# Down projections of a two-FFN layer: two ordinary units move ahead of the last two half products

## The chip, the cores and the metric

The kernel runs on one NeuronCore of a Trainium2 chip. The metric is the device time of one execution in microseconds (us); of several runs the median is given. Five engines work beside each other and meet at semaphores: TensorE (PE in the rows; PEld is its weight load), VectorE (DVE), ScalarE (ACT), GpSimd (POOL) and SyncE (SP), which issues most of the loads. Sixteen DMA engines move the data.

## The reference, cut to what matters

One decoder layer on 256 tokens of width 1024, in float32:

```
h = h + 1/2 * SwiGLU_a(RMSNorm(h))      # FFN 0: (silu(gate) * up) @ w_down, w_down is 2816 x 1024
h = h + mixer(RMSNorm(h))               # one input projection w_in, attention, w_out
h = h + 1/2 * SwiGLU_b(RMSNorm(h))      # FFN 1, same shapes
h = h + sigmoid(RMSNorm(h) @ W_pg) * (p @ W_pp)
out = RMSNorm(h)
```

The change is in the two down projections, `act (256 x 2816) @ w_down (2816 x 1024)`, and in the loads of what follows each: `w_in` after FFN 0 and `W_pp` (`w_ple_proj`) after FFN 1.

## The kernel before, in words

**Units.** All weights pass through as "units" of up to four chunks of 128 rows by 512 columns (1 MB). For each unit, two DMAs bring it in (line 539, or 585 for a quarter). ScalarE copies it, rounded, to `w_hi` (line 1313). VectorE subtracts to get the rest, `w_lo` (line 1717). TensorE multiplies three times (high by high, high by low, low by high: `exact3`, line 778). `w_hi` and `w_lo` are rings of four slots, so the copy of unit u waits until TensorE is through with unit u-4 (`unit_done`), and TensorE waits for `lo_ready`. A whole unit is 24 matmuls of 512 columns, a half product or a two-chunk unit is 12.

**The down projection.** The 15 items of `DOWN_ITEMS` (line 79) are done in this order by ScalarE, VectorE and TensorE; `D0 = U_DOWN[f]` is the first one's unit number, f is 0 or 1 for the two FFNs. Of the 22 chunks of rows, the last 14 are done plainly: here A0 to A3 are the units of the first 512 output columns (("n", 0, i) in the code) and B0 to B3 those of the last 512 (("n", 1, i)); A3 and B3 have two chunks. The first eight chunks are done by a scheme of seven half products s0 to s6 in place of eight (Strassen-Winograd): four quarters of the weight ("11", "12", "21", "22") are loaded, and sums of quarters serve as weights. The order before is A0 s0 A1 s1 A2 s2 A3 s3 s6 s4 B0 s5 B1 B2 B3. W0 and W1 are the two units that come next: the first two of `w_in` after FFN 0, the two of `w_ple_proj` after FFN 1.

**The sums of quarters.** `down_sum` (line 1884, instruction at line 1894) makes them on VectorE. The fourth, `down_sum(f, 3)`, is quarter 22 minus the rest of quarter 11 as it then stands: it gives s5's weight in `raw_d22` from `raw_d21` (quarter 21, which is s4's weight) and may start once s6 has been split.

**The banks.** The products meet in PSUM. ScalarE copies bank to bank where a product must start from an earlier one ("seeds", counted by `down_seeded`): line 1461 after s2, lines 1466 and 1467 after s3. These last two put s3's results into the accumulator of the second 512 columns.

**ScalarE's and VectorE's order.** Both run a loop over d (ScalarE d = 0 to 14, from line 1447 on; VectorE d = 0 to 12), each step ending in `split(D0 + d + 4)`, the copy or the subtraction of item d + 4. What a step does ahead of that stands in `if d == ...` blocks:

- ScalarE: seeds of line 1461 at d = 5, seeds of lines 1466 and 1467 at d = 7, small constants (lines 1474, 1476; FFN 0 only) and the squares of h (line 1324) at d = 9, and the first half of the next h (line 1351) at d = 13. For FFN 1 it turns one piece of p at d = 7 (line 1359).
- VectorE: `down_sum(f, 3)` at d = 5. At d = 7 stands what is here called the residual block: four `more_resid` (line 1899), `resid` (two of line 1725) and the transposes of `h_squares` (two of line 1753), in FFN 1 with a piece of p ahead of it (line 1799). At d = 10 small constants (lines 2036, 2040; FFN 0 only). After the loop come `h_part` (line 1789), the low part of the next h that TensorE needs for W0, and `last_rows` (lines 1777, 1753).

**SyncE's order.** After quarter 21: B1 when A2 is split, B0 when A3 is split, then after `down_sum(f, 3)` B2 and B3, then W0, W1 and so on, each when its slot of `raw` (u mod 4) is free. GpSimd issues the round trips through DRAM that transpose activations (`act_turn`, `h_turn`) and, after the eleventh `act_turn` of FFN 0, two writes of a bias table (lines 743 to 747).

Of the kernel before, what the change touches and what calls it, by code (L numbers as in the profile page):

```python
# [31 lines left out]
NB = F // FB  # L32
# [46 lines left out]
DOWN_ITEMS = [("n", 0, 0), ("s", 0), ("n", 0, 1), ("s", 1), ("n", 0, 2), ("s", 2), ("n", 0, 3), ("s", 3), ("s", 6),  # L79
              ("s", 4), ("n", 1, 0), ("s", 5), ("n", 1, 1), ("n", 1, 2), ("n", 1, 3)]  # L80
DITEM = {item: d for d, item in enumerate(DOWN_ITEMS)}
# [46 lines left out]


def loads_of(u):  # L130

    return sum(v not in S_UNITS and v not in D_UNITS for v in range(u % RING, u + 1, RING))

# [81 lines left out]
def build(nc, x, p, ffn1_norm, ffn1_w_gu, ffn1_w_down, mix_norm, w_in, w_gk_up, b_gk, gla_out_norm,  # L215
# [6 lines left out]
    with ctx:  # L222
# [270 lines left out]
        def raw_of(u):  # L493

            if u in D_UNITS:
                f, j = D_UNITS[u]
                return down_quad(f, ("11", "11", "11", "12", "21", "22", "22")[j])
            if u in S_UNITS:
                f, j = S_UNITS[u]
                return quad(f, ("11", "11", "11", "12", "21", "11", "22")[j])  # L500
            return raw[:, u % RING, :chunks_of(u) * N]

# [5 lines left out]
        def _(sp):  # L508
# [20 lines left out]
            def unit(w, c0, col, u, wait=True):  # L529

                if wait:
                    free(u)
                nk = chunks_of(u)
                slot = u % RING
                wv = w.rearrange("(c p) f -> p c f", p=P)
                dst = raw[:, slot, :nk * N].rearrange("p (k f) -> p k f", k=nk)
                for a in range(2):
                    r = slice(a * nk // 2, (a + 1) * nk // 2)
                    sp.dma_start(dst[:, r, :], wv[:, c0 + r.start:c0 + r.stop, col:col + N]
                                 ).then_inc(raw_in[slot], 16)  # L540

            def ffn(f):
# [55 lines left out]
                down_q("21")  # L598
                sp.wait_ge(lo_ready, D0 + DITEM["n", 0, 2] + 1)
                down_n(1, 1, False)  # L600
                sp.wait_ge(lo_ready, D0 + DITEM["n", 0, 3] + 1)
                down_n(1, 0, False)
                sp.wait_ge(w_sums, 8 * f + 8)
                down_n(1, 2)
                down_n(1, 3)

# [35 lines left out]
            ffn(0)  # L642
            for i, (b, kh) in enumerate(WIN_UNITS):
                if i == 6:
                    sp.wait_ge(h_back, 128)
                if i == 10:
                    sp.wait_ge(nat_back, 128)
                unit(w_in, CH * kh, WIN_BLOCKS[b][1], U_WIN + i)
            for v, (n, kh) in enumerate([(0, 1), (1, 1), (0, 0), (1, 0)]):
                unit(w_out, CH * kh, n * N, U_WOUT + v)  # L650
            sp.wait_ge(pr_back, 64 * MH // 2)
            ffn(1)
            for n in range(2):
                unit(w_ple_proj, 0, n * N, U_PROJ + n)
            for i, (n, kh) in enumerate(GATE_UNITS):
# [11 lines left out]
        def _(pool):  # L667
# [72 lines left out]

            for b in range(NB):
                act_turn(b)
            pool.wait_ge(bias_set, len(bucket_runs()) - BUCKETS // 2 + 2)
            pool.dma_start(row_dram, bias_row[:]).then_inc(row_out, 16)
            pool.wait_ge(row_out, 16)
# [28 lines left out]
        def _(pe):  # L774
# [159 lines left out]
            def down_product(f, j):  # L934
# [3 lines left out]
                slot = u % RING  # L938
                bank = [bank_a, bank_d, bank_b, bank_c, down_acc(f, 1, 0), down_acc(f, 1, 1), bank_b][j]

# [13 lines left out]
                if j == 3:  # L954
                    pe.wait_ge(down_seeded, 4 * f + 2)
                if j == 4:
                    pe.wait_ge(down_seeded, 4 * f + 4)
                for k in range(CH):
# [57 lines left out]
            def ffn(f):  # L1016
# [10 lines left out]
                for d, item in enumerate(DOWN_ITEMS):  # L1027
# [260 lines left out]
        def _(act_e):  # L1288
            A = nc.scalar.activation

            def split(v):
# [10 lines left out]
                elif v in S_UNITS:  # L1302
# [3 lines left out]
                    else:  # L1306
                        act_e.wait_ge(w_sums, 8 * f + (1, 2, 3, 5).index(j) + 1)
                else:
                    act_e.wait_ge(raw_in[slot], 32 * loads_of(v))
                if v >= RING:  # L1310
# [70 lines left out]
            def ffn(f):  # L1381
# [68 lines left out]
                for d in range(15):  # L1450
# [7 lines left out]
                    if d == 5:  # L1458

                        act_e.wait_ge(unit_done, D0 + DITEM["s", 2] + 1)  # L1460
                        A(bank_c, bank_b, ACT.Copy).then_inc(down_seeded, 1)
                    if d == 7:

# [235 lines left out]
        def _(dve):  # L1699
# [213 lines left out]
            def ffn(f):  # L1913
# [92 lines left out]
                for d in range(13):  # L2006
# [9 lines left out]
                    if d == 3:  # L2016
                        part(10)
                    if d == 5:
                        down_sum(f, 3)
                    if d == 7:  # L2020
# [6 lines left out]
                        more_resid(f, 1, bank_c)  # L2027
                        dve.wait_ge(unit_done, D0 + DITEM["s", 6] + 1)
                        more_resid(f, 0, bank_b)
                        resid(2 * f + 1, 0, 0.5)  # L2030
                        h_squares(f)
                    if f == 0 and d == 10:
                        for q in range(3):
# [365 lines left out]
```

## Time and profile before

| | us |
|---|---|
| median of 3 runs | 506.9 (506.44 to 507.04) |
| the profiled execution | 506.1 |
| its span, first to last instruction | 504.3 |
| mean granted clock of TensorE | 0.997 |
| PE busy | 493.4 (98% of the span) |
| DVE busy | 428.7 (85%) |
| ACT busy | 313.9 (62%) |
| POOL busy | 102.9 (20%) |

The span is one core's time from its first to its last instruction; the execution's own time is 1.8 us longer. Busy time of PE comes from pipelined matmuls whose ends are modelled, so two matmuls that follow each other overlap in the rows. In a row of the timeline the time in square brackets is how long the engine sat idle ahead of that row, and who ended it.

### The profile page before, as it was taken

How to read it: one execution, taken by the hardware profiler on the slowest of the kernel's cores; microseconds unless marked ns; L12 is line 12 of the kernel's file. 1: busy time of each engine (PE TensorE's matmuls, PEld its weight loads, DVE VectorE, ACT ScalarE, POOL GpSimd, SP SyncE). 2: the span in 40 equal slices, each digit the busy share in tenths (PEclk: the TensorE clock that was granted, in tenths of full speed). 3: DMA queues.
4: the chain of work that ended last, by engine and by line, in shares of the span. 5: the costliest groups of instructions: out<-in, count | busy, mean ns of one | idle time of the engine just before them, and what ended most of it. 6: DMA issues, size and time to landing. Idle time of an engine off the chain costs nothing.

```text
span 504.3 us, 6585 instructions
## 1 busy us (share of the span) xinstructions
PE 493.4 (98%) x2418; PEld 401.4 (80%) x2418; DVE 428.7 (85%) x525; ACT 313.9 (62%) x391; POOL 102.9 (20%) x191
## 2 busy tenths in 40 slices
PE   8999999999999989999999999999999999999994
PEld 5888888888888778887787888888888888878873
DVE  4899998879999966788986779898977999996965
ACT  4885564664657466777774564638565545773747
POOL 1303222224310202130321010222222441202200
PEclk9999999999999999999999999999999999999998
DMA  8979667987785797849365948883698778449702
GB/s 264 378 252 384 207 209 240 282 290 251 253 259 173 224 366 228 338 130 360 98 217 194 317 146 283 277 266 108 196 332 275 264 236 283 132 156 281 293 22 83
DMA packets 77295, 120.33 MB, mean 239 GB/s; under 512 B 6190, under 2 KB 44760, under 8 KB 77136
## 3 DMA queue, kind: packets, MB, share of 16 engines
q1 hardware_dynamic: 67776, 93.34, 55.7%
q0 software_dynamic: 9184, 26.25, 15.3%
q8 instruction: 19, 0.31, 0.2%
q10 hardware_dynamic: 304, 0.33, 0.2%
q14 instruction: 12, 0.10, 0.1%
HBM read 107.56 MB, written 13.91 MB: 241 GB/s over the span
## 4 chain that ended last, share of the span: by engine, by line
PE 70%; DVE 16%; DMA 6%; issue 4%; ACT 1%; POOL 1%; SPq 0%; DVEq 0%; ACTq 0%
PE acc L776 58%; PE turn L776 7%; DVE w_lo L1717 6%; PE side L776 4%; DMA act_dram<-act_sq 2%; DVE raw L1894 2%; DMA act_in<-act_dram 1%; DVE h L1899 1%; DVE a_loT L1799 1%; DMA raw<-in_ffn_w_gu 1%; DVE raw_d L1894 1%; DMA h_dram<-h_sq 1%; DVE sT_lo L1863 1%; POOL act_in L684 1%; PE turn L816 1%
## 5 line engine op out<-in xcount | busy, mean ns | idle before, releaser
L1717 DVE TENSOR_TENSOR w_lo<-raw,w_hi 128x2048 fp32r<-128x2048 f32 (+1 forms) x88 | 194.7, 2224 | 26.3 <-ACT w_hi L1313 26.0
L1313 ACT ACTIVATE w_hi<-raw 128x2048 fp32r<-128x2048 f32 (+1 forms) x88 | 163.2, 1865 | 61.7 <-PE acc L776 31.5
L776 PE MATMUL acc<-w_hi,hT_hi 128*128 128x512 f32 x432 | 169.9, 394 | 1.7 <-issue 1.3
L776 PE MATMUL acc<-w_hi,hT_lo 128*128 128x512 f32 x432 | 168.2, 390 | 0.0
L776 PE MATMUL acc<-w_lo,hT_hi 128*128 128x512 f32 x432 | 168.1, 390 | 0.0
L776 PEld LDWEIGHTS acc<-w_hi,hT_hi 128*128 128x128 f32 x432 | 81.0, 188 | 21.4 <-issue 3.7
L776 PEld LDWEIGHTS acc<-w_hi,hT_lo 128*128 128x128 f32 x432 | 81.1, 188 | 17.1
L776 PEld LDWEIGHTS acc<-w_lo,hT_hi 128*128 128x128 f32 x432 | 81.1, 188 | 16.5 <-DVE w_lo L2249 0.4
L684 POOL DMA_DIRECT2D act_in<-act_dram x92 | 50.1, 551 | 107.0 <-DMA act_dram<-act_sq 84.1
L776 PE MATMUL acc<-w_hi,a_hiT 128*128 128x512 f32 x128 | 50.1, 391 | 1.5 <-DVE w_lo L1717 1.5
L776 PE MATMUL acc<-w_lo,a_hiT 128*128 128x512 f32 x128 | 49.9, 390 | 0.0
L776 PE MATMUL acc<-w_hi,a_loT 128*128 128x512 f32 x128 | 49.8, 389 | 0.0
L1376 ACT ACTIVATE silu_g<-acc,rstd 128x256 f32<-128x256 f32 x36 | 15.1, 472 | 48.8 <-PE acc L776 43.3
L679 POOL DMA_DIRECT2D act_dram<-act_sq x23 | 12.9, 563 | 86.4 <-DVE act_sq L1909 86.2
L776 PEld LDWEIGHTS acc<-w_hi,a_hiT 128*128 128x128 f32 x128 | 24.0, 188 | 7.3 <-DVE w_lo L1717 2.4
L776 PEld LDWEIGHTS acc<-w_hi,a_loT 128*128 128x128 f32 x128 | 24.0, 188 | 5.1
L776 PEld LDWEIGHTS acc<-w_lo,a_hiT 128*128 128x128 f32 x128 | 24.0, 188 | 4.9
L695 POOL DMA_DIRECT2D h_dram<-h_sq x5 | 2.8, 555 | 96.4 <-DVE h_sq L1753 96.4
L1827 DVE SCALAR_TENSOR_TENSOR act<-acc,rstd,silu_g 128x256 f32<-128x256 f32 x36 | 15.7, 480 | 3.4 <-ACT silu_g L1376 3.4
L1909 DVE STREAM_TRANSPOSE act_sq<-act 128x256 f32<-128x256 f32 x44 | 16.9, 424 | 0.9 <-DMA act_dram<-act_sq 0.6
L1359 ACT ACTIVATE a_hiT<-act_in 128x512 fp32r<-128x512 f32 x22 | 13.6, 619 | 3.7 <-DMA act_in<-act_dram 3.7
L776 PE MATMUL turn<-w_hi,sT_hi 128*128 128x512 f32 x40 | 15.6, 389 | 0.0
(276 smaller groups left out, 645.8 us busy)
## 6 DMA issues: line engine op xcount, KB each, us to landing
raw<-in_ffn_w_gu SPq DMA_DIRECT2D x74, 512.0 KB, 5.4
raw<-in_ffn_w_down SPq DMA_DIRECT2D x32, 512.0 KB, 4.9
raw<-in_w_in SPq DMA_DIRECT2D x24, 512.0 KB, 7.4
act_dram<-act_sq POOLq DMA_DIRECT2D x23, 256.0 KB, 4.9
act_in<-act_dram POOLq DMA_DIRECT2D x92, 64.0 KB, 3.9
raw_s<-in_ffn_w_gu SPq DMA_DIRECT2D x8, 512.0 KB, 7.8
raw_d<-in_ffn_w_down SPq DMA_DIRECT2D x8, 512.0 KB, 6.8
raw<-in_w_out SPq DMA_DIRECT2D x8, 512.0 KB, 5.3
```

Source lines behind the costliest of these rows:

```text
L679: pool.dma_start(act_dram[g % 2], act_sq[:]).then_inc(act_out, 16)
L684: pool.dma_start(act_in[32 * j:32 * j + 32, g % 2, :].rearrange("p (i e) -> p i e", i=4), bass.AP(tensor=act_dram.tensor, offset=g % 2 * P ...
L776: return nc.tensor.matmul(o, lhsT, rhs, start=start, stop=stop, skip_group_check=True)
L816: return nc.tensor.transpose(o, src, ident[:k, :k])
L1313: A(hi, raw_of(v), ACT.Copy).then_inc(hi_ready, 1)
L1359: A(dst.rearrange("p j (m i e) -> p (j m) i e", m=M, i=4), act_in[:, par, :].rearrange("p (i k e) -> p k i e", i=4, k=4), ACT.Copy).then_i ...
L1376: A(silu_g[:, m, :], gate_src(f, b, m)[:, 0:FB], ACT.Silu, scale=rstd[:, 2 * f, m:m + 1]).then_inc(silu_ready, 1)
L1717: V.tensor_tensor(lo, raw_of(v), hi.bitcast(F32), ALU.subtract).then_inc(lo_ready, 1)
L1799: V.tensor_tensor(lo.rearrange("p j (m i e) -> p (j m) i e", m=M, i=4), act_in[:, par, :].rearrange("p (i k e) -> p k i e", i=4, k=4), hi. ...
L1827: V.scalar_tensor_tensor(out=act[:, m, :], in0=gate_src(f, b, m)[:, FB:N], scalar=rstd[:, 2 * f, m:m + 1], in1=silu_g[:, m, :], op0=ALU.mu ...
L1894: V.tensor_tensor(out, a, b, ALU.subtract).then_inc(w_sums, 1)
L1909: ins = V.transpose(view(act_sq[:], [[P, 4], [64, 2], [1, 32]], 32 * m), view(src[:, m, :], [[32, 4], [P, 2], [1, 32]]))
```

## The change

1. The order of items becomes A0 s0 A1 s1 A2 s2 A3 s3 s6 B0 B1 s4 s5 B2 B3.
2. ScalarE's seeds of lines 1466 and 1467 move from d = 7 to d = 6: from ahead of the copy of item 11 to ahead of the copy of item 10. TensorE's wait for them moves from s4 to B0.
3. VectorE's `down_sum(f, 3)` moves from d = 5 to d = 7, behind the residual block. s6 now adds into the accumulator of the first 512 columns instead of `bank_b`, and the block's wait for s6 alone goes.
4. VectorE waits for the split of W0 ahead of `h_part`, since W0 is now loaded into `raw_d21`, which lies where `hT_lo` lies.
5. Loads: B0 takes the slot of A2 when A2 is split, B1 that of A3, B2 that of quarter 12 when s3 is split, B3 follows B1's split, W1 follows B3 at once, and W0 goes where quarter 21 was, after `down_sum(f, 3)` and the split of s4.
6. GpSimd issues the first of the two bias writes ahead of the eleventh `act_turn` instead of behind it.

```
-              ("s", 4), ("n", 1, 0), ("s", 5), ("n", 1, 1), ("n", 1, 2), ("n", 1, 3)]
+              ("n", 1, 0), ("n", 1, 1), ("s", 4), ("s", 5), ("n", 1, 2), ("n", 1, 3)]
...
+RAW_SLOT = {U_DOWN[f] + d: (U_DOWN[f] + slot) % RING for f in range(2)
+            for d, slot in ((DITEM["n", 1, 0], 0), (DITEM["n", 1, 2], 3))}
+NEXT = [d + len(DOWN_ITEMS) for d in U_DOWN]
+def raw_slot(u):
+    return RAW_SLOT.get(u, u % RING)
...
-            return raw[:, u % RING, :chunks_of(u) * N]
+            if u in NEXT:
+                return raw_d21[:, :chunks_of(u) * N]
+            return raw[:, raw_slot(u), :chunks_of(u) * N]
...
+            def first_next(f):
+                if f:
+                    unit(w_ple_proj, 0, 0, U_PROJ, False)
+                else:
+                    win_unit(0, False)
+            def second_next(f):
+                if f:
+                    unit(w_ple_proj, 0, N, U_PROJ + 1, False)
+                else:
+                    win_unit(1, False)
...
                 sp.wait_ge(lo_ready, D0 + DITEM["n", 0, 2] + 1)
+                down_n(1, 0, False)
+                sp.wait_ge(lo_ready, D0 + DITEM["n", 0, 3] + 1)
                 down_n(1, 1, False)
-                sp.wait_ge(lo_ready, D0 + DITEM["n", 0, 3] + 1)
-                down_n(1, 0, False)
+                sp.wait_ge(lo_ready, D0 + DITEM["s", 3] + 1)
+                down_n(1, 2, False)
+                sp.wait_ge(lo_ready, D0 + DITEM["n", 1, 1] + 1)
+                down_n(1, 3, False)
+                second_next(f)
                 sp.wait_ge(w_sums, 8 * f + 8)
-                down_n(1, 2)
-                down_n(1, 3)
+                sp.wait_ge(lo_ready, D0 + DITEM["s", 4] + 1)
+                first_next(f)
...
             for b in range(NB):
+                if b == NB - 1:
+                    pool.wait_ge(bias_set, len(bucket_runs()) - BUCKETS // 2 + 2)
+                    pool.dma_start(row_dram, bias_row[:]).then_inc(row_out, 16)
                 act_turn(b)
-            pool.wait_ge(bias_set, len(bucket_runs()) - BUCKETS // 2 + 2)
-            pool.dma_start(row_dram, bias_row[:]).then_inc(row_out, 16)
...
-                bank = [bank_a, bank_d, bank_b, bank_c, down_acc(f, 1, 0), down_acc(f, 1, 1), bank_b][j]
+                bank = [bank_a, bank_d, bank_b, bank_c, down_acc(f, 1, 0), down_acc(f, 1, 1),
+                        down_acc(f, 0, 0)][j]
...
-                if j == 4:
-                    pe.wait_ge(down_seeded, 4 * f + 4)
...
+                    if n == 1 and i == 0:
+                        pe.wait_ge(down_seeded, 4 * f + 4)
...
-                    if d == 7:
+                    if d == 6:
                         act_e.wait_ge(acc_read, 2 * B_DOWN[f])
                         act_e.wait_ge(unit_done, D0 + DITEM["s", 3] + 1)
...
-                    if d == 5:
-                        down_sum(f, 3)
...
-                        dve.wait_ge(unit_done, D0 + DITEM["s", 6] + 1)
                         more_resid(f, 0, bank_b)
                         resid(2 * f + 1, 0, 0.5)
                         h_squares(f)
+                        down_sum(f, 3)
...
+                dve.wait_ge(lo_ready, D0 + 16)
                 h_part(2 * f + 1, 0)
```

## Rows read from the trace of the kernel before

**Rows 1.** The page's busy times: us, share of the span, instructions.

```profile
PE 493.4 (98%) x2418; PEld 401.4 (80%) x2418; DVE 428.7 (85%) x525; ACT 313.9 (62%) x391; POOL 102.9 (20%) x191
```

**Rows 2.** Waits of PE: us in total, times, longest us.

```profile
PE acc L776 <- DVE w_lo L1717: 1.5, 2, 0.9
PE acc L776 <- issue: 1.3, 1, 1.3
```

**Rows 3.** The chain in order of time, a whole unit: start us, us, what.

```profile
50.00 5.44 PE acc L776 x24
```

**Rows 4.** Timeline of PE, FFN 0: end of s3, start of s5, start of W0.

```profile
155.92 0.39 PE L776 MATMUL side<-w_hi,sT_lo 128*128 128x512 f32 x1
...
167.83 0.50 PE L776 MATMUL acc<-w_hi,a_hiT 128*128 128x512 f32 x1 [0.64 <-DVE w_lo L1717]
...
185.76 0.47 PE L776 MATMUL acc<-w_hi,hT_hi 128*128 128x512 f32 x1 [1.28 <-issue]
```

**Rows 5.** Timeline of DVE, FFN 0, from the split of s6 to h_part.

```profile
151.07 2.29 DVE L1717 TENSOR_TENSOR w_lo<-raw_d,w_hi 128x2048 fp32r<-128x2048 f32 x1
153.46 2.29 DVE L1894 TENSOR_TENSOR raw_d<-raw_d,raw 128x2048 f32<-128x2048 f32 x1
...
160.08 2.14 DVE L1899 SCALAR_TENSOR_TENSOR h<-side,h 128x512 f32<-128x512 f32 x3
...
165.52 2.25 DVE L1717 TENSOR_TENSOR w_lo<-raw_d,w_hi 128x2048 fp32r<-128x2048 f32 x1
...
172.09 0.69 DVE L2036 TENSOR_TENSOR lrw_pad<-lrw,lrw_pad 128x128 fp32r<-128x128 f32 x3
...
173.26 1.23 DVE L1717 TENSOR_TENSOR w_lo<-raw,w_hi 128x1024 fp32r<-128x1024 f32 x1
...
181.26 2.29 DVE L1717 TENSOR_TENSOR w_lo<-raw,w_hi 128x2048 fp32r<-128x2048 f32 x1 [4.30 <-ACT w_hi L1313]
183.48 2.18 DVE L1789 SCALAR_TENSOR_TENSOR hT_lo<-h_in,gains,hT_hi 128x128 fp32r<-128x128 f32 x8
```

**Rows 6.** Timeline of ACT, FFN 0, from the copy of B0 to those of B2, B3.

```profile
155.05 1.92 ACT L1313 ACTIVATE w_hi<-raw 128x2048 fp32r<-128x2048 f32 x1 [1.74 <-DMA raw<-in_ffn_w_down]
156.88 0.58 ACT L1466 ACTIVATE acc<-turn 128x512 f32<-128x512 f32 x1
...
157.86 1.91 ACT L1313 ACTIVATE w_hi<-raw_d 128x2048 fp32r<-128x2048 f32 x1
...
161.48 0.69 ACT L1474 ACTIVATE lrw_pad<-lrw 128x128 fp32r<-128x128 f32 x3
...
164.29 0.63 ACT L1324 ACTIVATE junk<-h 128x512 bf16<-128x512 f32 x1 [1.82 <-DVE h L1725]
...
165.68 2.85 ACT L1313 ACTIVATE w_hi<-raw 128x2048 fp32r<-128x2048 f32 x2
```

**Rows 7.** DMA issues from 158 us (B2): KB each, median us to landing.

```profile
raw<-in_ffn_w_down SPq DMA_DIRECT2D x2, 512.0 KB, 4.5
```

**Rows 8.** Timeline of PE, FFN 1: end of s3, start of s5, a gate unit.

```profile
441.32 0.39 PE L776 MATMUL side<-w_hi,sT_lo 128*128 128x512 f32 x1
...
453.46 0.50 PE L776 MATMUL acc<-w_hi,a_hiT 128*128 128x512 f32 x1 [0.87 <-DVE w_lo L1717]
...
482.53 0.50 PE L776 MATMUL acc<-w_hi,hT_hi 128*128 128x512 f32 x1 [0.15 <-DVE hT_lo L1789]
```

**Rows 9.** Timeline of ACT, FFN 1: the seed after s3.

```profile
441.81 0.58 ACT L1466 ACTIVATE acc<-turn 128x512 f32<-128x512 f32 x1 [0.43 <-PE side L776]
```

**Rows 10.** Timeline of DVE, FFN 1: the piece of p and the split of s5.

```profile
445.11 0.69 DVE L1799 TENSOR_TENSOR pT_lo<-act_in,pT_hi 128x512 fp32r<-128x512 f32 x1
...
451.16 2.25 DVE L1717 TENSOR_TENSOR w_lo<-raw_d,w_hi 128x2048 fp32r<-128x2048 f32 x1
```

**Rows 11.** DMA issues at 167.8 us (W0), KB each, median us to landing.

```profile
raw<-in_w_in SPq DMA_DIRECT2D x2, 512.0 KB, 4.0
```

**Rows 12.** DMA issues at 170.0 us (W1), KB each, median us to landing.

```profile
raw<-in_w_in SPq DMA_DIRECT2D x2, 512.0 KB, 8.4
```

More of the change, by code:

```diff
@@ L127 @@
 D_UNITS = {U_DOWN[f] + DITEM["s", j]: (f, j) for f in range(2) for j in range(7)}
+RAW_SLOT = {U_DOWN[f] + d: (U_DOWN[f] + slot) % RING for f in range(2)
[3 more added lines that the diff above has]
+    return RAW_SLOT.get(u, u % RING)
 def loads_of(u):
-    return sum(v not in S_UNITS and v not in D_UNITS for v in range(u % RING, u + 1, RING))
+    return sum(v not in S_UNITS and v not in D_UNITS and v not in NEXT and raw_slot(v) == raw_slot(u) for v in range(u + 1))
 def h_backs(i):
@@ L371, in build @@
         down_seeded = sem("down_seeded")
+        next_in = sem("next_in")
         x_sums = sem("x_sums")
@@ L533, in unit @@
                 nk = chunks_of(u)
-                slot = u % RING
+                arrived = next_in if u in NEXT else raw_in[raw_slot(u)]
                 wv = w.rearrange("(c p) f -> p c f", p=P)
-                dst = raw[:, slot, :nk * N].rearrange("p (k f) -> p k f", k=nk)
+                dst = raw_of(u).rearrange("p (k f) -> p k f", k=nk)
                 for a in range(2):
@@ L539, in unit, with win_unit @@
                     sp.dma_start(dst[:, r, :], wv[:, c0 + r.start:c0 + r.stop, col:col + N]
-                                 ).then_inc(raw_in[slot], 16)
+                                 ).then_inc(arrived, 16)
+            def win_unit(i, wait=True):
+                b, kh = WIN_UNITS[i]
+                unit(w_in, CH * kh, WIN_BLOCKS[b][1], U_WIN + i, wait)
+            def first_next(f):
[8 more added lines that the diff above has]
+                    win_unit(1, False)
             def ffn(f):
@@ L642, in _ @@
             ffn(0)
-            for i, (b, kh) in enumerate(WIN_UNITS):
+            for i in range(2, len(WIN_UNITS)):
                 if i == 6:
@@ L647, in _ @@
                     sp.wait_ge(nat_back, 128)
-                unit(w_in, CH * kh, WIN_BLOCKS[b][1], U_WIN + i)
+                win_unit(i)
             for v, (n, kh) in enumerate([(0, 1), (1, 1), (0, 0), (1, 0)]):
@@ L652, in _ @@
             ffn(1)
-            for n in range(2):
-                unit(w_ple_proj, 0, n * N, U_PROJ + n)
             for i, (n, kh) in enumerate(GATE_UNITS):
@@ L1307, in split @@
                         act_e.wait_ge(w_sums, 8 * f + (1, 2, 3, 5).index(j) + 1)
+                elif v in NEXT:
+                    act_e.wait_ge(next_in, 32 * (NEXT.index(v) + 1))
                 else:
-                    act_e.wait_ge(raw_in[slot], 32 * loads_of(v))
+                    act_e.wait_ge(raw_in[raw_slot(v)], 32 * loads_of(v))
                 if v >= RING:
```

## The prediction

> **What bounds the kernel now.** The page's busy times come first: PE is busy for 98% of the span [rows 1], so the kernel runs at TensorE's pace and only its pauses can be won or lost. The waits of PE tell how few these are: two of 1.5 us in all that end with a subtraction of VectorE, and one of 1.3 us [rows 2]. The timeline places them. Two stand ahead of s5, one in each FFN [rows 4, 8]. One stands ahead of W0 after FFN 0 [rows 4]; its row says "issue", but h_part's last instruction, 183.48 + 2.18 = 185.66, ends 0.1 us before it [rows 5], so W0 waits for VectorE too. A small one stands ahead of a gate unit near the end [rows 8].
>
> A pause costs more than its bracket. A whole unit takes 5.44 us for 24 matmuls [rows 3], 0.23 us each, while a lone one lasts 0.39; so 0.16 is added, and the first matmul after a pause is 0.08 to 0.11 longer. That gives 0.64 + 0.27 = 0.91 ahead of s5 in FFN 0, 1.28 + 0.16 + 0.08 = 1.52 ahead of W0, 0.87 + 0.27 = 1.14 ahead of s5 in FFN 1, and 0.42 at the gate unit. TensorE's own work doesn't change: the same matmuls in another order. So at best the change gives 0.91 + 1.52 + 1.14 = 3.6 us, plus the 0.42 at the gate unit if its loads also come earlier.
>
> In the stretch ahead of s5 VectorE is full: from the split of s6 at 151.07 to that of s5 at 165.52 every instruction follows on the one before, as no row there has a bracket [rows 5]. The diff moves its subtraction of quarters (at 153.46, 2.29 long; with the overlap of two that follow each other 2.2 [rows 5]) behind the residual block, and puts two whole units ahead of s4. I ask whether VectorE is full then, too.
>
> **FFN 0, step by step.** TensorE: s6 starts at 155.92 + 0.23 = 156.15 [rows 4] and lasts 2.72, half a unit. Then B0 and B1 with 5.44 each: s4 is wanted at 169.75, where s5 was wanted at 166.9 before.
>
> ScalarE, item 10 (now B1): the seeds stand ahead of its copy now, and they need all of s3. s3's last matmul ends at 155.92 + 0.39 = 156.31; in FFN 1 the seed starts 0.10 after that (441.32 + 0.39 = 441.71 against 441.81 [rows 8, 9]), so 156.41 here. Both seeds took 157.86 - 156.88 = 0.98 [rows 6]. B1's copy runs from 157.39 to 159.31. Before, item 10's copy began at 155.05, when its load had landed, ahead of the seeds [rows 6]. The load is not late now: it is issued at the same place in SyncE's order.
>
> VectorE has B0 split by about 155.6, as its subtraction follows s6's (151.07 + 2.2 + 2.2, [rows 5]), and then has nothing to do until 159.34: 3.7 us idle. Then B1's subtraction (2.2, the distance of 181.26 and 183.48), the residual block (165.52 - 160.08 = 5.44), the sum of quarters (2.2), s4's subtraction (2.25) [rows 5]: 159.34, 161.55, 166.99, 169.19, end 171.44. TensorE follows 0.06 later (165.52 + 2.25 = 167.77 against 167.83 [rows 4, 5]), at 171.50, not at 169.75. **The pause ahead of s4 is 1.75 + 0.11 = 1.86 us**, where 0.91 stood ahead of s5.
>
> Behind it: s5's copy waits for the sum of quarters, which ends at 166.99 + 2.29 = 169.28; with the restart I take 169.3. Everything of ScalarE is queued behind that: s5's copy 1.81 (157.86 to 161.48 is two), the constants 1.0 (161.48 to 164.29 less 1.82 idle), the squares 1.39 (164.29 to 165.68) [rows 6]. B2's copy starts at 173.5 and ends at 175.4; its subtraction ends at 177.7. TensorE does s4 and s5 in 171.50 + 0.11 + 5.44 = 177.05. **A new pause of 0.70 + 0.11 = 0.81 us stands ahead of B2.** TensorE is through with B2 and B3 at 177.75 + 0.11 + 8.16 = 186.02.
>
> VectorE from B2's subtraction on (175.45): 2.2, constants 1.17 (172.09 to 173.26), B3 1.15, W0 2.2, W1 2.2, h_part 2.18 [rows 5]: it ends at 186.57, and W0 starts at 186.67. **That pause shrinks from 1.52 to 0.73.** W0 started at 185.76 [rows 4], so FFN 0 loses 0.91 us: 1.86 + 0.81 + 0.73 less 0.91 and 1.52 gives 0.97; I take 0.9.
>
> W0's load is the cover here. It is issued when s4 is split, at 171.5; VectorE wants it copied by 179.97, so it may take 6.5 us. Before it took 4.0 in the median of its two DMAs when it was alone [rows 11], 8.4 for the next pair, among other loads [rows 12]. W1 goes out some 10 us earlier now, B2 and B3 earlier still, so W0 has only h's round trip beside it: I take the first value.
>
> **FFN 1** goes the same way without the constants. Seeds 441.81 [rows 9], B1's copy 442.79 to 444.70, its subtraction from 444.73, the piece of p and the block 451.16 - 445.11 = 6.05 [rows 10], sum 2.2, s4's subtraction 2.25: end 457.44, s4 at 457.50. TensorE wants it at 441.55 + 2.72 + 10.88 = 455.15: **a pause of 2.35 + 0.11 = 2.46 us** against 1.14. s5's copy 455.3 to 457.1, squares to 458.5, B2's copy to 460.4, subtraction to 462.7; TensorE is through with s5 at 463.05, so no second pause, by 0.3 us. FFN 1 loses 1.3 us. The end follows the last down unit by h's round trip; the 0.42 at the gate unit may come back, as the other loads beside that trip wait for VectorE's splits and not for TensorE's end. Its bounds are 0 and 0.42; no row is nearer to either, so I take 0.2.
>
> **Costed at nothing:** the bias write on GpSimd, 12 KB, ahead of a wait for VectorE that is there already; TensorE's wait for the seeds, which end at 157.4 and are wanted at 158.87; s6's new bank, as the block comes later than s6 now; VectorE's wait for W0's split, which lies a whole subtraction back; the second half of h after FFN 0, whose trip starts right behind h_part as before and so moves with W0. If the bias write held up the eleventh round trip, A3 would wait; its bounds are 0 and its own 2 us.
>
> **The sum:** 0.9 + 1.3 - 0.2 = 2.0 us slower. The sum is made against the profiled execution's 506.1 us (span 504.3 and 1.8 around it), so 508.1; the median, 506.9, lies 0.8 above that execution, so 508.9.
>
> **A rule beside a row.** B2's load goes out from 158 us and takes 4.5 [rows 7], and s4 ends at 161.6; yet its copy starts at 165.68, after ScalarE sat idle 1.82 us for the squares ahead of it [rows 6]. A ready copy didn't pass a waiting instruction. The Trainium skill, "PSUM — Partial Sum Buffer", section "Engine vs sequencer instructions", says that "ScalarE/VectorE/GpSimdE queues are strict FIFO"; the trace agrees. By that rule the seeds hold up B1's copy and the sum is as above; if copies could pass, the first rival's would hold.
>
> **The rivals.** *Faster, the pauses close.* If B1's copy ran at 155.05, as item 10's did [rows 6], VectorE would stay full: s4's subtraction would end at 157.0 + 2.2 + 5.44 + 2.2 + 2.25 = 169.1, before 169.75, and about 3.5 us would go: 503.4. For it: VectorE has 2.2 us less to do ahead of B1, and s4's subtraction has 2.72 us more time than s5's had. It decides at 1.75 us: so much earlier must B1's copy end. Against it: the seeds stand first in the code and s3 ends at 156.31. Chance 0.12.
>
> *No change.* Some 1 us of the three pauses is off, say the squares or the block run under a wait I have put in series, and the gate pause closes: 507.5. The pauses are differences of long sums, so errors of 0.3 in each are possible. Chance 0.13.
>
> *Slower still, W0 is late.* If its load takes what W1's did, from issue at 170.0 to the subtraction at 181.26 [rows 5] 11.3 us, W0's subtraction starts at 182.8, W1's and h_part push the start of W0 to 189.5, 2.8 later: 511.7. It decides at 6.5 us of load. Chance 0.08.
>
> *The forecast* keeps 0.67.
>
> **The numbers.** 0.2% is 1.0 us, about what a measurement of this kernel can tell from no change. Slower: 0.67 + 0.08 = 0.75; same 0.13; faster 0.12. The range from 506.4 to 511.0 takes in the forecast with its bounds, most of "no change" and a W0 load that is late by a part; left out are the first rival and the last one's end.
>
> **What would show it.** In the new trace: ScalarE's two seeds ahead of the copy of item 10; 3 to 4 us of VectorE's idle time ahead of B1's subtraction, ended by that copy; pauses of PE of 1.9 and 2.5 us ahead of s4, ended by VectorE; one of 0.8 ahead of B2 in FFN 0 alone; h_part still last ahead of W0. If VectorE isn't idle there, the first step is wrong. If it is and s4 doesn't wait, the length of the chain behind it is wrong.

## The result, and the profile after

The changed kernel takes 510.2 us at the median of nine runs (509.58 to 512.25), the kernel before 506.9, so the medians lie 3.3 us apart. The ratio, which counts fast runs alone and so leaves out one of before at 620.5 us, is 1.0085, with a 95% interval from 1.0062 to 1.0108: about 4.3 us slower, clear of noise (3.1 to 5.5). The profiled execution of the changed kernel took 510.12 us, 4.0 above that of before (506.1). Its span is 508.3 us, also 4.0 above, and its mean granted clock is 0.993.

The waits of PE after the change (us in all, times, the longest; the lines have shifted, L813 is the matmul of `exact3`, L1757 the subtraction that gives `w_lo`):

```profile
PE acc L813 <- DVE w_lo L1757: 4.2, 3, 2.2
PE acc L813 <- issue: 1.7, 1, 1.7
```

Before, these two rows had 1.5 us in two waits and 1.3 in one [rows 2]. The waits on VectorE now add up to 2.7 us more. The timeline of PE in FFN 0 places two of the three, ahead of s4 and of B2, and below them the one ahead of W0:

```profile
155.45 0.39 PE L813 MATMUL side<-w_hi,sT_lo 128*128 128x512 f32 x1
...
171.02 0.50 PE L813 MATMUL acc<-w_hi,a_hiT 128*128 128x512 f32 x1 [1.58 <-DVE w_lo L1757]
...
177.17 0.50 PE L813 MATMUL acc<-w_hi,a_hiT 128*128 128x512 f32 x1 [0.40 <-DVE w_lo L1757]
...
187.32 0.47 PE L813 MATMUL acc<-w_hi,hT_hi 128*128 128x512 f32 x1 [1.68 <-issue]
```

s3 ends 0.47 us earlier than in the execution of before [rows 4], so the two executions already differ by that much there. With 0.16 for the restart and 0.07 to 0.10 for the longer first matmul, as in the prediction, the three pauses cost 1.84, 0.65 and 1.91 us: 4.40 where before had 2.43 (0.91 ahead of s5 and 1.52 ahead of W0).

Where they come from is to be read in ScalarE's and VectorE's timelines of the same stretch. ScalarE first: seeds, B1's copy, s5's copy, B2 and B3, and W0's copy.

```profile
155.94 0.58 ACT L1506 ACTIVATE acc<-turn 128x512 f32<-128x512 f32 x1 [3.10 <-PE side L813]
156.43 0.58 ACT L1507 ACTIVATE acc<-side 128x512 f32<-128x512 f32 x1
156.91 1.92 ACT L1353 ACTIVATE w_hi<-raw 128x2048 fp32r<-128x2048 f32 x1
...
168.79 1.91 ACT L1353 ACTIVATE w_hi<-raw_d 128x2048 fp32r<-128x2048 f32 x1 [8.16 <-DVE raw_d L1934]
...
172.89 2.85 ACT L1353 ACTIVATE w_hi<-raw 128x2048 fp32r<-128x2048 f32 x2
178.67 1.92 ACT L1353 ACTIVATE w_hi<-raw_d 128x2048 fp32r<-128x2048 f32 x1 [2.93 <-DMA raw_d<-in_w_in]
```

VectorE: B0's subtraction, B1's, the block, the sum of quarters, those of s4 and s5, B2, W0, and `h_part`.

```profile
152.88 2.29 DVE L1757 TENSOR_TENSOR w_lo<-raw,w_hi 128x2048 fp32r<-128x2048 f32 x1
158.86 2.29 DVE L1757 TENSOR_TENSOR w_lo<-raw,w_hi 128x2048 fp32r<-128x2048 f32 x1 [3.69 <-ACT w_hi L1353]
161.07 2.13 DVE L1939 SCALAR_TENSOR_TENSOR h<-side,h 128x512 f32<-128x512 f32 x3
...
166.51 2.25 DVE L1934 TENSOR_TENSOR raw_d<-raw_d,raw 128x2048 f32<-128x2048 f32 x1
168.68 4.48 DVE L1757 TENSOR_TENSOR w_lo<-raw_d,w_hi 128x2048 fp32r<-128x2048 f32 x2
174.82 2.29 DVE L1757 TENSOR_TENSOR w_lo<-raw,w_hi 128x2048 fp32r<-128x2048 f32 x1 [1.66 <-ACT w_hi L1353]
...
180.62 2.29 DVE L1757 TENSOR_TENSOR w_lo<-raw_d,w_hi 128x2048 fp32r<-128x2048 f32 x1 [1.20 <-ACT w_hi L1353]
...
185.03 2.18 DVE L1829 SCALAR_TENSOR_TENSOR hT_lo<-h_in,gains,hT_hi 128x128 fp32r<-128x128 f32 x8
```

The bracket of 3.69 us is the heart of it. Before, VectorE had no idle time from 151.07 to the split of s5 [rows 5]; now it waits for a copy that stands behind the seeds, and the chain behind that wait has no gap until s4 is split. The bracket of 1.20 is the other thing to see: ScalarE had sat idle for 2.93 us ahead of W0's copy, waiting for its DMA, and that lateness runs on through W1's subtraction and `h_part` to TensorE at 187.32.

W0's load stands in the DMA issues of the changed kernel from 170.8 us on (KB each, median us to landing). Its two DMAs are issued at 171.06 and 171.47 and the later one lands at 178.65, 7.6 us after the first issue. The first of the four reads of h's round trip goes out at 170.63, ahead of it, and three more beside it.

```profile
raw_d<-in_w_in SPq DMA_DIRECT2D x2, 512.0 KB, 5.8
h_in<-h_dram POOLq DMA_DIRECT2D x3, 128.0 KB, 5.1
```

In FFN 1 the pause ahead of s4 stands at 459.10, and behind it the profile has something that the one of before has not in this stretch:

```profile
459.10 0.50 PE L813 MATMUL acc<-w_hi,a_hiT 128*128 128x512 f32 x1 [2.18 <-DVE w_lo L1757]
...
459.95 0.63 PE L813 MATMUL acc<-w_hi,a_hiT 128*128 128x512 f32 x1
460.38 0.63 PE L813 MATMUL acc<-w_lo,a_hiT 128*128 128x512 f32 x1
...
463.33 0.39 PE L813 MATMUL acc<-w_hi,a_loT 128*128 128x512 f32 x1
463.55 0.39 PE L813 MATMUL acc<-w_hi,a_hiT 128*128 128x512 f32 x1
```

From 459.95 on the matmuls follow each other by 0.43 us instead of 0.23. The windows of the same stretch (us, PE busy, granted clock, DMA share, GB/s) give the reason: the granted clock was at its lower level, 1.2 GHz, for 3.4 us (a mean of 0.59 over 4.20 us).

```profile
456.30:459.10 2.80, 0.62 (x4) 1.00 0.46 187
459.10:463.30 4.20, 4.20 (x11) 0.59 0.78 213
463.30:467.00 3.70, 3.70 (x18) 1.00 0.90 255
```

s4 and s5 took 7.20 us there instead of 5.55, so 1.65 went. The pause ahead of the gate unit, 0.42 us before [rows 8], is gone.

The profiled executions then add up: pauses in FFN 0 +1.97, the earlier end of s3 -0.47, the pause ahead of s4 in FFN 1 2.45 against 1.14, +1.31, the clock +1.65, the gate unit -0.42. Together +4.04, and the spans differ by 4.0.

### The profile page after: what moved, and what is told of

It is laid out like the page before. It is cut to its first block, busy times and chain, and to the rows that moved or that the text cites. A ratio compares the mean times of both kernels' runs of the same rounds, so it can differ in the third digit from the quotient of the medians.

```text
span 508.3 us, 6585 instructions
## 1 busy us (share of the span) xinstructions
PE 494.5 (97%) x2418; PEld 402.6 (79%) x2418; DVE 429.1 (84%) x525; ACT 313.4 (62%) x391; POOL 102.9 (20%) x191
## 4 chain that ended last, share of the span: by engine, by line
PE 91%; DVE 5%; ACT 2%; issue 2%; ACTq 0%; DVEq 0%
PE acc L813 74%; PE turn L813 9%; PE side L813 6%; DVE w_lo L1757 2%; ACT w_hi L1353 1%; DVE h L1939 1%; PE turn L853 1%; DVE raw_d L1934 1%; DVE h L1765 0%; DVE h_sq L1793 0%; ACT acc L1507 0%; DVE h L2368 0%; ACT junk L1364 0%; DVE gate L2367 0%; ACT res L1733 0%
## 5 line engine op out<-in xcount | busy, mean ns | idle before, releaser
L1757 DVE TENSOR_TENSOR w_lo<-raw,w_hi 128x2048 fp32r<-128x2048 f32 (+1 forms) x86 | 191.3, 2232 | 31.9 <-ACT w_hi L1353 31.7
L1353 ACT ACTIVATE w_hi<-raw 128x2048 fp32r<-128x2048 f32 (+1 forms) x86 | 160.1, 1873 | 49.6 <-PE acc L813 33.9
L813 PE MATMUL acc<-w_hi,hT_hi 128*128 128x512 f32 x432 | 169.7, 393 | 1.9 <-issue 1.7
L813 PE MATMUL acc<-w_hi,hT_lo 128*128 128x512 f32 x432 | 168.2, 390 | 0.0
L813 PE MATMUL acc<-w_lo,hT_hi 128*128 128x512 f32 x432 | 168.1, 390 | 0.0
L813 PEld LDWEIGHTS acc<-w_hi,hT_hi 128*128 128x128 f32 x432 | 81.0, 188 | 20.8 <-issue 3.4
L813 PEld LDWEIGHTS acc<-w_hi,hT_lo 128*128 128x128 f32 x432 | 81.1, 188 | 17.2
L813 PEld LDWEIGHTS acc<-w_lo,hT_hi 128*128 128x128 f32 x432 | 81.1, 188 | 16.5 <-DVE w_lo L2288 0.4
L813 PE MATMUL acc<-w_hi,a_hiT 128*128 128x512 f32 x128 | 50.9, 398 | 4.2 <-DVE w_lo L1757 4.2
L813 PE MATMUL acc<-w_lo,a_hiT 128*128 128x512 f32 x128 | 50.5, 394 | 0.0
L813 PE MATMUL acc<-w_hi,a_loT 128*128 128x512 f32 x128 | 50.4, 394 | 0.0
L813 PEld LDWEIGHTS acc<-w_hi,a_hiT 128*128 128x128 f32 x128 | 24.3, 190 | 10.4 <-DVE w_lo L1757 5.4
L813 PEld LDWEIGHTS acc<-w_hi,a_loT 128*128 128x128 f32 x128 | 24.5, 191 | 5.3
L1353 ACT ACTIVATE w_hi<-raw_d 128x2048 fp32r<-128x2048 f32 (+1 forms) x8 | 14.5, 1810 | 22.9 <-DVE raw_d L1934 16.4
L813 PEld LDWEIGHTS acc<-w_lo,a_hiT 128*128 128x128 f32 x128 | 24.5, 191 | 5.0
L1757 DVE TENSOR_TENSOR w_lo<-raw_d,w_hi 128x2048 fp32r<-128x2048 f32 (+1 forms) x8 | 17.0, 2151 | 1.9 <-ACT w_hi L1353 1.9
```

Of the source, the lines that this page charges most:

```text
L813: return nc.tensor.matmul(o, lhsT, rhs, start=start, stop=stop, skip_group_check=True)
L1353: A(hi, raw_of(v), ACT.Copy).then_inc(hi_ready, 1)
L1757: V.tensor_tensor(lo, raw_of(v), hi.bitcast(F32), ALU.subtract).then_inc(lo_ready, 1)
```

## Experiments

Twelve runs were made, two of them of the kernel before and of the changed kernel once more. The times of before beside them vary with the chip and the runs (506.2 to 507.2 at the median), so ratios count. Diffs are against the changed kernel unless another is named.

**The pauses ahead of s4: the seeds back behind item 10's copy.**

```
-                    if d == 6:
+                    if d == 7:
                         act_e.wait_ge(acc_read, 2 * B_DOWN[f])
```

> The changed kernel with the two seeds back at d = 7, behind the copy of B1. Theory (ScalarE's order): B1's copy starts when its load lands, some 2.3 us earlier in FFN 0 and 3 us earlier in FFN 1; VectorE's 3.7 us of idle time shrink to under 1.5; the pauses ahead of s4 (1.84 and 2.45 us) go to 0, and with them the 3.4 us at 1.2 GHz in FFN 1; the time falls by 4 to 6 us, to 504.5 to 506.5. Rival (the work that stands ahead of s4's split on VectorE, the block and the sum of quarters, is too long wherever B1's copy is): the pauses stay above 1.5 us and the time at 510.

Measured: 504.45 us (503.28 to 506.51), ratio to before 0.9937 [0.9909, 0.9966]. The waits of PE in this kernel, and ScalarE's timeline:

```profile
PE acc L813 <- issue: 1.7, 1, 1.7
...
PE acc L813 <- DVE hT_lo L1829: 1.2, 1, 1.2
PE acc L813 <- DVE w_lo L1757: 0.4, 1, 0.4
```

```profile
155.62 1.92 ACT L1353 ACTIVATE w_hi<-raw 128x2048 fp32r<-128x2048 f32 x1 [2.77 <-DMA raw<-in_ffn_w_down]
157.44 0.58 ACT L1506 ACTIVATE acc<-turn 128x512 f32<-128x512 f32 x1
```

B1's copy starts when its load has landed, at 155.62 and not at 156.91, and the seeds follow it. That is 1.3 us earlier, not the 2.3 that were expected, and it is enough: neither FFN has idle time ahead of s4 (a restart of 0.26 us is left in each), and all eight runs have a mean clock of 0.996 or more. Of the rows above, the 1.7 us stand ahead of W0, the 1.2 ahead of the gate unit, the 0.4 ahead of B2. One moved line turns a kernel that is 0.85% slower into one that is 0.6% faster. Without the seeds in front of B1's copy there are no pauses ahead of s4; whether the seeds alone make them is what the next two runs ask.

**The seeds alone, in the kernel before.**

```
-                    if d == 7:
+                    if d == 6:
                         act_e.wait_ge(acc_read, 2 * B_DOWN[f])
```

> The kernel before with one part of the change alone: the two seeds at d = 6, ahead of the copy of item 10 (there B0). Theory (ScalarE's order): B0's copy waits for s3 and the seeds, VectorE idles ahead of B0's split, s5's split ends 1.4 us later in FFN 0 and 1.8 us in FFN 1, the pauses ahead of s5 grow from 0.91 to 2.3 and from 1.14 to 2.9 us, and the time rises by 2.5 to 3.5 us, to 509 to 510.5, more where the clock falls behind the longer pause. Rival (the harm needs the new order of items): the time stays within 1 us of 506.8.

Measured: 509.89 us (508.78 to 510.11), ratio 1.0064 [1.0042, 1.0085]. The pause stands ahead of s5 now, here in FFN 0; in FFN 1 its bracket is 2.44:

```profile
168.87 0.50 PE L776 MATMUL acc<-w_hi,a_hiT 128*128 128x512 f32 x1 [1.87 <-DVE w_lo L1717]
```

The move of two short copies is harmful in the old order, too. The clock fell to 1.2 GHz behind both pauses, for 3.4 us each. The pauses ahead of W0 (1.52 us before) and ahead of the gate unit (0.42) are gone in this profile, so a part of what s5 loses is won back behind it: its span is 3.8 us above before, where the two pauses and the clock come to some 6.1.

**The sum of quarters back at d = 5.**

```
                     if d == 3:
                         part(10)
+                    if d == 5:
+                        down_sum(f, 3)
...
                         h_squares(f)
-                        down_sum(f, 3)
```

> The changed kernel with the sum of quarters back at d = 5. Theory: VectorE does it in the 3.7 us in which it idles, so the block and s4's split end 2.2 us earlier; the pause ahead of s4 goes from 1.84 to 0 in FFN 0 and from 2.45 to about 0.25 in FFN 1, the one ahead of B2 (0.65) goes; W0's pause stays at about 2; the time falls by 4 to 5 us, to 505 to 506.5. Rival (VectorE is full, and the sum only pushes B0's and B1's splits): a pause of up to 2 us appears ahead of B0 or B1 and the time stays at 510.

Measured: 507.1 us (505.12 to 512.11), ratio 1.0002 [0.9973, 1.0031]. The pauses ahead of s4 go, as expected, since VectorE does the sum in its idle time. So in the new order the pauses need both moves, the seeds ahead of B1's copy and the sum of quarters behind the block: taking back either one removes them. But the gain is smaller than expected. The profile, of the slowest run (512.11), shows what else waits:

```profile
PE acc L813 <- issue: 3.3, 1, 3.3
PE acc L813 <- DVE hT_lo L1829: 3.0, 1, 3.0
```

The first row is W0: its load, issued at 168.97, lands at 177.78, 8.8 us later. The second is the gate unit, and there the granted clock was at 1.2 GHz for 6.8 us (485.06 to 491.88). So the mechanism was right, and part of what it frees is lost to loads; how much of that belongs to a median run one profile can't tell.

**W0's pause: W0 loaded ahead of W1, into the slot that W1 had.**

```
-            for d, slot in ((DITEM["n", 1, 0], 0), (DITEM["n", 1, 2], 3))}
-NEXT = [d + len(DOWN_ITEMS) for d in U_DOWN]
+            for d, slot in ((DITEM["n", 1, 0], 0), (DITEM["n", 1, 2], 3), (len(DOWN_ITEMS), 0))}
+NEXT = [d + len(DOWN_ITEMS) + 1 for d in U_DOWN]
...
-                second_next(f)
+                first_next(f)
                 sp.wait_ge(w_sums, 8 * f + 8)
                 sp.wait_ge(lo_ready, D0 + DITEM["s", 4] + 1)
-                first_next(f)
+                second_next(f)
...
-                dve.wait_ge(lo_ready, D0 + 16)
+                dve.wait_ge(lo_ready, D0 + 17)
```

> The changed kernel with W0 and W1 changed over: W0 is loaded early into the slot of B0, W1 late into the place of quarter 21. Theory (W0's load, slowed by h's round trip beside it, sets the pause ahead of W0): W0's split follows B3's with no idle time, the pause ahead of W0 falls from 1.9 to about 0.7 us, the time falls by 1.2 us, to 509. Rival (W1's load takes its place, or h's round trip itself is last): the pause stays at 1.9 us and the time at 510.

Measured: 508.52 us (507.69 to 511.92), ratio 1.0029 [1.0006, 1.0051], 1.7 us below the changed kernel. TensorE's row at W0, and ScalarE's row that holds the copies of B2, B3 and W0 without idle time:

```profile
186.49 0.47 PE L813 MATMUL acc<-w_hi,hT_hi 128*128 128x512 f32 x1 [0.49 <-issue]
```

```profile
173.22 4.65 ACT L1353 ACTIVATE w_hi<-raw 128x2048 fp32r<-128x2048 f32 x3
```

The pause is 0.49 + 0.16 + 0.08 = 0.73 us: to the hundredth what the prediction has for W0 with a load in time. The pauses ahead of s4 (1.58 and 2.18) are as they were.

**Why the load is slow: h's reads held back until W0 has landed.** GpSimd waits for W0 ahead of the four reads of the first round trip. It was run once, for its profile.

```
                 pool.wait_ge(h_out, 16 * (i + 1))
+                if (s, n) == (1, 0):
+                    pool.wait_ge(next_in, 32)
```

> The changed kernel with one more wait on GpSimd: in FFN 0 the reads of h's round trip start only when W0 has landed. Theory (W0's load is slow because the trip's reads run beside it): W0 lands 4.5 to 5.5 us after its issue, where it took 7.6; the trip's reads land 4 to 5 us after that and the pause ahead of W0 is then theirs. Rival (W0's load is slow by itself at this place or in this buffer): it takes over 7 us again.

Measured: 512.99 us in one run. The DMA issues from 170.8 us, and ScalarE's row of W0's copy:

```profile
raw_d<-in_w_in SPq DMA_DIRECT2D x2, 512.0 KB, 4.0
```

```profile
176.06 1.92 ACT L1355 ACTIVATE w_hi<-raw_d 128x2048 fp32r<-128x2048 f32 x1 [0.23 <-DMA raw_d<-in_w_in]
```

Issued at 171.16, W0 lands at 176.04, in 4.9 us instead of 7.6. So the reads beside it cost it 2.7 us, as one execution of each kernel shows it. They come too late themselves here, so W0's pause is longer (2.82): this takes the mechanism apart and mends nothing.

**The clock: something for TensorE to do ahead of s4.** Fourteen short matmuls stand ahead of s4's wait, first in both FFNs:

```
+                if j == 4:
+                    for _ in range(FILL):
+                        mm(bank_a[:, 0:T], a_hiT[:, 0, 0:P], a_hiT[:, 0, :], True, True)
                 pe.wait_ge(lo_ready, u + 1)
```

> The changed kernel with 14 matmuls of 256 columns ahead of the wait of s4, into a bank that nobody reads, so that TensorE works through most of the pause (about 1.6 of 1.7 and 2.3 us). Theory (the fall of the granted clock in FFN 1 comes from the idle stretch): the granted clock stays at its upper level behind s4, s4 and s5 take 5.5 us together where they took 7.2, no run shows a mean clock under 0.995, and the time falls by 1 to 1.7 us, to 508.5 to 509.2. Rival (the clock falls whatever TensorE does there, or the spread of times has nothing to do with it): the time stays at 510.2, with runs at 0.989 to 0.993.

Measured: 510.85 us (509.93 to 511.89), ratio 1.0087 [1.0062, 1.0113]. Five of six runs have a mean clock of 0.998 or more, so the clock did stay up; the time did not fall. In the profile W0's pause (bracket 2.04) and one at 200.87 us (0.84) have grown. Since the matmuls also stand in FFN 0, where they may move what follows, they were put into FFN 1 alone (`j == 4 and f == 1`):

> Fourteen short matmuls stand ahead of s4's wait in FFN 1 alone (they write an accumulator that nobody reads afterwards), so that TensorE is not still for 2.2 us there, while s4 still starts when VectorE has split it. FFN 0 is as in the changed kernel. Theory (the clock's fall behind that pause is a cost of its own, 1.65 us in the profiled execution): the granted clock stays at 2.4 GHz behind s4 in FFN 1, s4 and s5 take 5.5 us instead of 7.2, the mean clock is 0.997 or more in most runs, and the median falls by 0.5 to 1.6 us against the changed kernel (its runs with a whole clock stay where they are, those at 0.989 to 0.993 come down to them). Rival (what the fall takes is given back behind it, by a shorter wait at the gate units or by loads that land meanwhile): the clock stays up but the median stays within 0.5 us of the changed kernel's.

Measured: 509.7 us (508.43 to 511.87), ratio 1.0055 [1.0033, 1.0076]. Ten of twelve runs have a clock of 0.996 or more; the changed kernel, run beside it, was at 510.24. That is 0.5 less, at the edge between theory and rival, with intervals that overlap. The profiled run is the slowest of the twelve, and its W0 is late again:

```profile
188.55 0.47 PE L814 MATMUL acc<-w_hi,hT_hi 128*128 128x512 f32 x1 [2.75 <-issue]
```

The same matmuls with W0 loaded first, so that neither W0's load nor the clock should matter:

> W0 loaded ahead of W1, as tried before (508.5), with the fourteen short matmuls ahead of s4 in FFN 1 as well. W0's pause is away, so only s4's two pauses are left. Theory (the clock costs net): nearly all runs have a mean clock of 0.996 or more and lie at 507.5 to 508.3, as those runs of the kernel without the short matmuls that had a whole clock; ratio to before about 1.002. Rival (given back): runs stay spread over 507.7 to 510.5 and the median stays at 508.5.

Measured: 508.54 us (507.76 to 510.92), ratio 1.0034 [1.0015, 1.0052]. The windows around s4 in FFN 1:

```profile
455.00:457.80 2.80, 2.32 (x17) 1.00 0.46 187
457.80:462.00 4.20, 4.17 (x18) 1.00 0.72 208
462.00:466.00 4.00, 4.00 (x19) 1.00 1.00 266
```

The clock stays at 2.4 GHz there, and all twelve runs have a mean of 0.996 or more, and yet the median is that of the kernel without the short matmuls, 508.52. The theory fails here: six runs lie at 507.76 to 508.16, as it wanted, but the other six at 508.9 to 510.9 with a whole clock. At the median, keeping the clock up gained nothing here. Yet in the kernel without the short matmuls the four runs with a lower mean clock (0.992 to 0.995) have a median of 509.5 and the eight others 508.0. So long times and a fallen clock go together, but that the fall is what makes a time long is not shown: a late load makes it longer, and also makes a pause behind which the clock can fall, as behind W0 (2.75 us) in the profile above.

**Each kernel again, for its spread.** The changed kernel unchanged:

> The changed kernel unchanged, once more, for a second profile and a second set of runs. Theory: its runs fall in two groups, those with a mean clock of 0.996 or more and those at 0.989 to 0.995, and the second group is 1.0 to 2.0 us slower at the median; the profile shows pauses ahead of s4 of 1.6 and 2.2 us (brackets) again, and W0's load takes 7 us or more from issue to landing. Rival (the spread comes from when loads land): the groups by clock overlap, with medians within 0.7 us of each other, and the time goes with W0's load.

Measured: 510.24 us (508.94 to 511.99), ratio 1.0064 [1.0035, 1.0093]. The profiled execution has a span of 507.6 us, 3.3 above before. It has the same pause in FFN 1 with no fall of the clock behind it, and W0's copy waits even longer, 3.11 us, for its load:

```profile
459.34 0.50 PE L813 MATMUL acc<-w_hi,a_hiT 128*128 128x512 f32 x1 [2.18 <-DVE w_lo L1757]
459.68 0.39 PE L813 MATMUL acc<-w_lo,a_hiT 128*128 128x512 f32 x1
459.91 0.40 PE L813 MATMUL acc<-w_hi,a_loT 128*128 128x512 f32 x1
```

```profile
178.98 1.92 ACT L1353 ACTIVATE w_hi<-raw_d 128x2048 fp32r<-128x2048 f32 x1 [3.11 <-DMA raw_d<-in_w_in]
```

All 17 runs of the changed kernel by mean clock: 0.996 or more, five runs, median 509.8; 0.989 to 0.995, twelve runs, median 511.4. The 1.5 us between them are what the theory wanted, but the groups overlap, as the rival has it (508.94 is in the second). Split further, the eight runs at 0.992 to 0.995 have a median of 510.2, only 0.3 above the first group, and the four at 0.989 or 0.990 have 512.2, 2.4 above it.

The kernel before, unchanged:

> The kernel before, unchanged, for the clock of each of its runs. If the granted clock explains the spread of its times (504.2 to 508.7 us), the runs at 504 to 507 us show a mean clock of 0.997 and those at 508.5 us one of 0.993 or lower, with a stretch at 1.2 GHz behind a pause of TensorE. If the spread has another cause, slow and quick runs show the same clock.

Measured: 506.35 us (505.02 to 508.92), ratio 0.9986 [0.9964, 1.0008]. Two of the four runs above 507 have a clock below 0.994; the profiled one (508.57) has 0.997, and there TensorE waited 1.64 us for the seeds ahead of s4, which before has not in the shown profile. ScalarE's rows give the reason:

```profile
160.08 0.47 PE L776 MATMUL acc<-w_hi,a_hiT 128*128 128x512 f32 x1 [1.64 <-ACT acc L1467]
```

```profile
157.05 1.92 ACT L1313 ACTIVATE w_hi<-raw 128x2048 fp32r<-128x2048 f32 x1 [4.33 <-DMA raw<-in_ffn_w_down]
158.87 0.58 ACT L1466 ACTIVATE acc<-turn 128x512 f32<-128x512 f32 x1
```

Item 10's load came 2 us later than in [rows 6], and the seeds, which s4 needs in the order before, stood behind its copy. The spread is in part the clock, in part when loads land; the expectation was half right.

**The good parts alone.** Seeds back and W0 loaded first:

> The changed kernel with the seeds back at d = 7 and W0 loaded early, W1 late: both repairs together. If the two costs are separate (order on ScalarE, and W0's load beside h's round trip), the gains add: no pause ahead of s4, the pause ahead of W0 under 1 us, and a time of 502.5 to 504, 1 us or more below the seeds' repair alone (504.45) and 3 to 4 us below the kernel before. If the pause ahead of W0 is set by h's round trip once s4 is early, the time stays at 504.5.

Measured: 503.86 us (502.79 to 504.89), ratio 0.9948 [0.9928, 0.9968]. Pauses of 0.2 to 0.5 us are left ahead of B2, W0 and two later units. By the ratio this kernel is no faster than the one with the seeds back alone (0.9937): W0's pause is shorter in the profile, 0.50 against 1.67 us, but that the two gains add up in time is not shown. Last, with the sum of quarters back at d = 5 as well, so that the new order of items stands without the three other moves:

> Seeds behind the copy of item 10, the sum of quarters at d = 5 and W0 loaded ahead of W1: the new order of items with none of the three other moves. Theory: with the seeds back no pause is left ahead of s4, so moving the sum back as well gains nothing there; B2's pause of 0.6 goes, as s5's copy no longer waits for the sum: 503.0 to 503.9, 0 to 0.8 us below the kernel with seeds and W0 alone (503.9). Rival (all the order of VectorE's work matters at W0): VectorE reaches h_part later or earlier by the 2.2 us moved, and the median moves by over 1 us from 503.9.

Measured: 502.23 us (501.84 to 503.54), ratio 0.9913 [0.9886, 0.9940]: 4.4 us faster than before and 1.6 us below the kernel without the earlier sum (0.35% by the ratios, whose intervals just overlap). That is twice what the theory had, and the move of over 1 us that the rival had. PE's waits and ScalarE's copy of item 10 in this kernel:

```profile
PE acc L813 <- DVE junk L2277: 1.2, 1, 1.2
PE acc L813 <- DVE hT_lo L1829: 0.3, 1, 0.3
```

```profile
155.25 1.93 ACT L1353 ACTIVATE w_hi<-raw 128x2048 fp32r<-128x2048 f32 x1 [2.37 <-DMA raw<-in_ffn_w_down]
157.07 0.58 ACT L1506 ACTIVATE acc<-turn 128x512 f32<-128x512 f32 x1
```

The first wait is in every one of these kernels (it is not in the down projections). No idle time is left ahead of s4, B2 or W0. The sum's place matters as far as W0, because s5's copy stands behind it on ScalarE, B2's behind that, and `h_part` at the end of the row.

## Why the prediction was right or wrong, point by point

*Direction, and the mechanism of s4's pauses: right.* Forecast were 508.9 us, 2.0 slower than before; measured were 510.2, 3.3 slower by the medians and 4.3 by the ratio. The seeds ahead of B1's copy, VectorE idle for 3.7 us (3.69 measured in both FFNs), the chain of block, sum and split behind it, and a pause ahead of s4 ended by VectorE are all in the profile. The kernels with the seeds moved, alone or back, show that their place makes the pauses; the one with the sum of quarters moved back shows that the sum's place behind the block is needed for them as well, as in the prediction's chain. The first rival, "the pauses close", is what the new order does when the seeds are back: 503.4 was its price, 502.2 to 504.5 were measured. The Trainium skill, "PSUM — Partial Sum Buffer", section "Engine vs sequencer instructions", calls ScalarE's queue strictly first in, first out; the runs agree, since B1's copy waited behind the seeds until 156.91 when its load had landed at 154.62, and ran at 155.62, as soon as its load had landed, when it was put ahead of them.

*The pauses' sizes: right.* 1.86 was forecast ahead of s4 in FFN 0 and 1.84 came, 2.46 and 2.45 in FFN 1, 0.81 and 0.65 ahead of B2, which is in FFN 0 alone.

*The step that failed is W0's load*, "W0 has only h's round trip beside it: I take the first value". The forecast took the load that it called alone, 4.0 us at the median of its two DMAs [rows 11], and not the next pair's 8.4 [rows 12], and so left W0 a pause of 0.73. Measured were 5.8 by that median and 7.6 us from first issue to last landing, over the 6.5 at which the prediction had set the limit, and a pause of 1.91 (1.86 + 0.23 = 2.09 in the second profile): 1.2 to 1.4 us more than the term. The round trip alone was enough: W0 was issued 0.4 us behind the first of its reads, and without the reads it took 4.9 us. The load of [rows 11] was not alone either: it was issued 1.2 us ahead of the reads and took 4.9 from first issue to last landing; that of [rows 12] went out among them and took 9.3. W0's now lies between the two, so they were bounds, and the forecast took the lower one. In the second profile, which has a whole clock, the span is 3.3 us above before, 1.3 over the forecast, and W0's pause alone makes 1.36 of that. With W0 loaded first the pause was the 0.73 of the sum, and the whole kernel was 0.29% or 0.34% slower than before, 1.5 to 1.7 us, where the sum says 2.0. The rival "W0 is late" had the place right, and its price, 2.8 us more, was that of the longer load.

*A term that the sum had not: the granted clock.* In the first profile it is the larger miss: 1.65 us of the 4.0 are s4 and s5 at 1.2 GHz behind the pause in FFN 1. That this execution missed the forecast by no more than 2.0 is luck in part: 1.65 for the clock and 1.18 for W0 stand against 0.47 (s3's earlier end), 0.22 (the gate unit) and 0.16 (B2). The second profile has the same pause without a fall and is still 3.3 us longer than before. Between runs with and without a fall lie 1.5 us in two kernels, but the short matmuls that kept the clock up took back 0.5 us in one of them and nothing in the other; that the clock's cost at the median is over zero is not shown.

*Costed at nothing, and so it was:* TensorE's wait for the seeds, s6's bank, and the wait for W0's split ahead of `h_part` end none of PE's waits. The bias write was not tried by itself; the pause that it could have made ahead of A3 is not in the profile, where TensorE has none between A3 and s4.

*The gate unit:* bounds 0 and 0.42, taken 0.2. All of it came back in the first profile, in which TensorE comes there late by the fallen clock; in the second, without a fall, the bracket is 0.35, 0.2 more than before. So the forecast's reason, loads that come earlier, is not borne out.

*What stays open:* whether the fall of the clock slows a median run, of which the gate unit's pause gives back a part; why the kernel with both repairs is no faster than the one with the seeds back; and what else spreads the runs by 2 to 3 us at a whole clock, beyond the late loads that some profiles show.

## What to carry to other kernels

Before a short instruction is moved up in an engine's order, look at what was running while it waited: here a copy whose data had long landed was put behind two seeds of 0.98 us, and the engine behind it lost 3.7. When a load gets a new place, ask first what goes out beside it there: here the same load in its old company gave only the lower bound. Where a change has several parts, try the core without the rest: the new order without the moves of the seeds, the sum and W0's load was 0.9% faster, and these three took all of that and nearly as much again.

## What the runs showed of the hardware that was not expected

**A load beside h's round trip.** 1 MB in two DMAs took 4.9 us from first issue to last landing when issued 1.2 us ahead of the trip's reads (W0 before) or without them, 7.6 to 8.7 us when issued 0.4 to 1.0 us behind the first read (W0 in five profiles, the changed kernel's two among them), and 9.3 with the four reads around it and W0's load just ahead (W1 before, 170.00 to 179.29). Being ahead is no rule: with the sum of quarters early W0 went out 2.5 us ahead of the reads and took 8.8, and in the kernel with W0 first it went out 9.7 us ahead, right behind B3's load, and took 8.1. That the reads cost W0 its 2.7 us in the changed kernel is shown, in one execution; what sets the time in the other cases is not.

**The granted clock behind a pause.** It fell to 1.2 GHz for 3.4 us behind pauses with brackets of 1.87 and 2.44 (seeds alone), 2.18 (the changed kernel, and that with W0 first), 2.75 and 2.82 (W0 in two experiments), and for 6.8 us at one of 3.04 (the gate unit, sum early). It did not fall behind the same 2.18 in two other profiles, nor behind 2.04, nor behind 3.30 at W0. So the length of the pause alone doesn't decide it, in these rows.
